# Two buffers for gathered token rows, and compression weights requested ahead of a wait, in a hybrid decoder step

### Which function is being tuned?

```python
def nsa_compress(rows, pe, w1, w2):
    ...
    blocks = (rows[:, idx] + pe).reshape(bsz, n_cmp, CMP_LEN * d)
    return jax.nn.gelu(blocks @ w1) @ w2
...
    gate = jnp.einsum('nk,nke->ne', top_w, jax.nn.one_hot(top_i, N_EXPERTS, dtype=f32))
    h = jax.nn.silu(jnp.einsum('nd,edf->nef', xt, w_gate)) * jnp.einsum('nd,edf->nef', xt, w_up)
    y = jnp.einsum('nef,efd->nd', h * gate.astype(h.dtype)[..., None], w_down)
...
    return layer_norm(DEEPNORM_ALPHA * x + moe(x, w_router, w_gate, w_up, w_down), ln_g[1], ln_b[1])
```

### Which lines change?

The token rows get two buffers, the even tiles' at `R_X` and the odd tiles' 5 D behind it (tiles from 20 on use the first alone). A token gather waits for the gather before it to land, and for the tile before that to be turned and scaled, in place of the tile just before it. GpSimd's turns 1 to 15 are written out; the loop keeps those from 16 on, and the table of stored counts, read by a register load in each turn, becomes arithmetic on the turn's number. In SyncE's queue the four small loads of the compression (position rows and second weights) move ahead of the wait for the convolution, and its two large weight matrices ahead of the store of the convolution's last rows.

```diff
@@ -509,7 +509,6 @@
         gate2 = more(TOP_K, TILES)
         e_cmp = more(MAX_GENERAL, NE - 1)[0:1]
         e_f = more(T_TRIPS + 1)[0:1]
-        stored_by = at(R_X + 3 * D, NG * 2, GROUP).bitcast(I32)[0:1]
         partner_vals = ge_tile.rearrange("p c s -> p (c s)")[:, 0:TOP_K * TILES * NSL].rearrange("p (c s) -> p c s", s=NSL)
         no_partner, idx_a = more(NSL), more(NSL)
         last_row = more(1)
@@ -517,7 +516,8 @@
         EW = KD * 2 * F + F // P * D
         R_EW = [R_WO + 2 * D + i * EW for i in range(N_EW)]
         assert R_EW[1] == R_WO + KD * D and R_EW[2] <= R_UV
-        x_slot = at(R_X, D)
+        X_STEP = 5 * D
+        assert 6 * D == X_STEP + D
         xT_slot = at(R_X + 2 * D, KD, P)
         y_slot = at(R_X + 4 * D, D)
         sil = at(R_X + 6 * D, F)
@@ -526,6 +526,13 @@
         N_AX = 5
         partner_rows, last_partners, z_row, out_row = [at(R_W + (N_AX + i) * D, D) for i in range(4)]
         squares = at(R_X + D, D)
+
+        def x_slot(t):
+
+            if isinstance(t, int):
+                return at(R_X + (t % 2 * X_STEP if t < STATIC else 0), D)
+            odd = (t % 2) * ((t + (64 - STATIC)) // 64 * -1 + 1)
+            return arena[:, bass.ds(odd * X_STEP + R_X, D)]
 
         def scaled_x(t):
 
@@ -867,17 +874,16 @@
 
             sp.wait_ge(v_ready, TILES)
             store(gmlp_v_s[0].rearrange("b t h d -> (b t) (h d)"), uv[0:NS, NT, GW:2 * GW])
+            for c in range(2):
+                sp.dma_start(pe_rows[:, c * DH:(c + 1) * DH], nsa_cmp_pe[0, c]).then_inc(cmp_w_in, 16)
+                sp.dma_start(cmp_w2[:, c, :], nsa_cmp_w2[0, c]).then_inc(cmp_w_in, 16)
             sp.wait_ge(z_used, 12)
+            for c in range(2):
+                sp.dma_start(cmp_w1[:, c], nsa_cmp_w1[0, c].rearrange("(l p) n -> p l n", p=2 * DH)
+                             ).then_inc(cmp_w_in, 16)
             for f in range(2):
                 fs = slice(f * P, f * P + P)
                 store_slow(conv_p[0, 0, :, fs].rearrange("j p -> p j"), z_p[:, f, SEQ:SEQ + 2], conv_p_stored)
-
-
-            for c in range(2):
-                sp.dma_start(cmp_w1[:, c], nsa_cmp_w1[0, c].rearrange("(l p) n -> p l n", p=2 * DH)
-                             ).then_inc(cmp_w_in, 16)
-                sp.dma_start(pe_rows[:, c * DH:(c + 1) * DH], nsa_cmp_pe[0, c]).then_inc(cmp_w_in, 16)
-                sp.dma_start(cmp_w2[:, c, :], nsa_cmp_w2[0, c]).then_inc(cmp_w_in, 16)
             sp.wait_ge(rows_cleared, 1)
             sp.wait_ge(sh_parts, 6)
             for b in range(2):
@@ -1078,21 +1084,20 @@
             pool.memset(nsa_shift, 0.0).then_inc(rows_cleared, 1)
 
 
-            def gather_x1(col, n):
+            def gather_x1(col, n, t):
 
                 pool.tensor_copy(tok_now[:], slot_tok[:, col]).then_inc(tok_set, 1)
                 pool.wait_ge(x1_stored, 16 * TILES)
                 pool.wait_ge(tok_set, n)
-                pool.indirect_dma_start(x_slot[:], None, x1_dram,
+                pool.indirect_dma_start(x_slot(t if isinstance(t, int) else STATIC), None, x1_dram,
                                         bass.IndirectOffsetOnAxis(ap=tok_now[:], axis=0)).then_inc(xs_in, 16)
 
-            def gather_partner(dst, col, n, used):
+            def gather_partner(dst, col, n, used, own=0):
 
                 if isinstance(n, int):
                     stored = 16 * (n + (n % GROUP == MIXED))
                 else:
-                    stored = pool.value_load(stored_by[:].rearrange("o g t -> o (g t)")[:, bass.ds(n, 1)],
-                                             min_val=16, max_val=16 * MAX_SLOTS)
+                    stored = pool.to_reg(n * 16 + 16 * own)
                 if used is not None:
                     pool.wait_ge(partner_used, used)
                 pool.tensor_copy(partner_now[:], partner_of[:, col]).then_inc(partner_set, 1)
@@ -1114,36 +1119,40 @@
                                         ).then_inc(y_stored, 16)
 
             pool.wait_ge(slots_ready, 1)
-            gather_x1(slice(0, 1), 1)
+            gather_x1(slice(0, 1), 1, 0)
             last = last_tile(pool)
             slot_rows = y_dram.rearrange("s p d -> (s p) d")
 
             def next_x(t):
 
-                pool.wait_ge(xs_turned, t * 2 + 2)
-                pool.wait_ge(ax_ready, t + 1)
-                gather_x1(bass.ds(t + 1, 1), t + 2 if isinstance(t, int) else pool.to_reg(t + 2))
+                pool.wait_ge(xs_in, t * 16 + 16)
+                if not isinstance(t, int) or t > 0:
+                    general = (t + (64 - STATIC)) // 64
+                    pool.wait_ge(xs_turned, (t + general) * 2)
+                    pool.wait_ge(ax_ready, t + general)
+                gather_x1(bass.ds(t + 1, 1), t + 2 if isinstance(t, int) else pool.to_reg(t + 2), t + 1)
 
             last_slot, last_token = pool.to_reg(NSL * P - 1), pool.to_reg(TOK - 1)
             before, before2 = last_tile(pool, 1), last_tile(pool, 2)
             next_x(0)
-            pool.iota(stored_by[:], pattern=[[16 * GROUP, NG * 2], [16, GROUP]], base=0, channel_multiplier=0
-                      ).then_inc(pool_step, 1)
-            pool.wait_ge(pool_step, 12)
-            pool.iota(stored_by[:, 0:NG, MIXED:MIXED + 1], pattern=[[16 * GROUP, NG], [16, 1]], base=16 * (MIXED + 1),
-                      channel_multiplier=0).then_inc(pool_step, 1)
             next_x(1)
             next_x(2)
             pool.wait_ge(indices_ready, 1)
             pool.memset(partner_rows[:], 0.0).then_inc(pool_step, 1)
             pool.memset(last_partners[:], 0.0).then_inc(pool_step, 1)
-            pool.wait_ge(pool_step, 15)
+            pool.wait_ge(pool_step, 13)
             next_x(3)
             gather_partner(partner_rows[:], slice(1, 2), 1, None)
-            with pool.Fori(1, last - 2) as n:
+            def turn(n):
+
                 next_x(n + 3)
-                gather_partner(partner_rows[:], bass.ds(n + 1, 1), n + 1, n)
+                gather_partner(partner_rows[:], bass.ds(n + 1, 1), n + 1, n, own=1)
                 store_finished(out_row[:], bass.ds(n, 1), n)
+
+            for n in range(1, STATIC - 4):
+                turn(n)
+            with pool.Fori(STATIC - 4, last - 2) as n:
+                turn(n)
             next_x(last + 1)
             arrived = pool.to_reg(before * 16)
             gather_partner(partner_rows[:], bass.ds(before, 1), before, before2)
@@ -1435,7 +1444,7 @@
                 act.wait_ge(xs_in, t * 16 + 16)
                 if freed is not None:
                     act.wait_ge(z_done, freed)
-                nc.scalar.activation(scaled_x(t), x_slot[:], ACT.Copy, scale=ALPHA).then_inc(ax_ready, 1)
+                nc.scalar.activation(scaled_x(t), x_slot(t), ACT.Copy, scale=ALPHA).then_inc(ax_ready, 1)
 
             def copy_rows(n):
 
@@ -2106,12 +2115,13 @@
 
 
 
-            def turn_slots(n_in):
-
-                pe.wait_ge(xs_in, n_in)
+            def turn_slots(t):
+
+                pe.wait_ge(xs_in, t * 16 + 16)
+                rows = x_slot(t if isinstance(t, int) else STATIC)
                 for k in range(KD):
                     ins = nc.tensor.transpose(psum[4 + k // 4][:, (k % 4) * P:(k % 4 + 1) * P],
-                                              x_slot[:, k * P:(k + 1) * P], ident[:])
+                                              rows[:, k * P:(k + 1) * P], ident[:])
                     if k % 4 == 3:
                         ins.then_inc(xs_turned, 1)
 
@@ -2172,7 +2182,7 @@
 
             def slot_tile(t):
                 gate_up(t)
-                turn_slots(t * 16 + 32)
+                turn_slots(t + 1)
                 if isinstance(t, int) and t > 0:
                     down_loaded(t - 1)
                 if not isinstance(t, int) or t > 0:
@@ -2185,7 +2195,7 @@
 
             pe.wait_ge(slots_ready, 1)
             last = last_tile(pe)
-            turn_slots(16)
+            turn_slots(0)
             for t in range(STATIC - 1):
                 gate_up_loaded(t)
                 slot_tile(t)
```

### What did one profiled run look like?

The page is one execution under the profiler, slowest core; times in us unless marked ns, Lnnn a source line. Parts: engine busy times, 40 slices in busy tenths (PEclk is TensorE's granted clock), DMA queues, the critical chain, the costliest instruction groups (busy, mean ns, idle before and its releaser), DMA issues.

```text
span 1142.7 us, 14414 instructions
## 1 busy us (share of the span) xinstructions
PE 1040.9 (91%) x4838; PEld 555.5 (49%) x4838; DVE 463.5 (41%) x993; ACT 379.4 (33%) x715; POOL 114.8 (10%) x186
## 2 busy tenths in 40 slices
PE   7999999999999978999999989999368999898990
PEld 6745755444556634345545544444263444443340
DVE  3111334325755541243134413332750346464664
ACT  0101333445632323544342201111102445463662
POOL 4100000000000010000000000000001144333342
PEclk9999999999999998999999979999659999999995
DMA  8301542252212232112751262211139998969641
GB/s 251 108 28 52 180 142 81 72 181 73 65 65 74 74 43 76 37 38 38 74 148 56 82 234 74 74 47 55 65 122 377 318 321 268 366 239 357 244 154 67
DMA packets 117956, 154.90 MB, mean 136 GB/s; under 512 B 29034, under 2 KB 91818, under 8 KB 117866
## 3 DMA queue, kind: packets, MB, share of 16 engines
q1 hardware_dynamic: 92778, 103.98, 29.8%
q10 hardware_dynamic: 16224, 29.65, 7.3%
q0 software_dynamic: 8896, 20.47, 5.0%
HBM read 136.32 MB, written 49.58 MB: 163 GB/s over the span
## 4 chain that ended last, share of the span: by engine, by line
PE 66%; DMA 13%; DVE 6%; issue 4%; SPq 4%; ACT 4%; POOL 1%; ACTq 0%; POOLq 0%; DVEq 0%
PE psum_all L1527 19%; PE psum_all L2050 10%; PE psum_all L1643 7%; PE psum_all L1598 5%; DMA arena<-slot_rows,partner_now 4%; DMA arena<-x_scratch,tok_now 3%; PE psum_all L1674 3%; PE psum_all L1708 3%; PE psum_all L2141 3%; DMA slot_rows<-arena 2%; PE psum_all L1732 2%; SPq L812 1%; SPq L815 1%; PE psum_all L1671 1%; DMA arena<-in_w_out 1%
## 5 line engine op out<-in xcount | busy, mean ns | idle before, releaser
L1527 PE MATMUL psum_all<-arena 128*128 128x512 f32 (+7 forms) x800 | 231.3, 460 | 0.7 <-DMA arena<-in_w_in 0.7
L1527 PEld LDWEIGHTS psum_all<-arena 128*128 128x128 f32 (+1 forms) x800 | 128.5, 179 | 89.9 <-issue 63.2
L2050 PE MATMUL psum_all<-arena 128*128 128x512 f32 (+1 forms) x288 | 121.0, 603 | 0.5 <-DMA arena<-in_w_out 0.5
L2141 PE MATMUL psum_all<-arena 128*128 128x512 f32 (+1 forms) x256 | 116.0, 607 | 1.1 <-ACT arena L1431 0.8
L1183 ACT ACTIVATE psum_all<-psum_all,neg_max 128x128 f32<-128x128 f32 (+7 forms) x96 | 65.6, 683 | 105.0 <-DVE neg_max L2313 104.6
L1643 PE MATMUL psum_all<-arena 128*128 128x384 f32 (+1 forms) x288 | 92.5, 474 | 0.0
L2050 PEld LDWEIGHTS psum_all<-arena 128*128 128x128 f32 (+1 forms) x288 | 51.1, 187 | 64.2 <-issue 63.2
L2141 PEld LDWEIGHTS psum_all<-arena 128*128 128x128 f32 x256 | 48.7, 195 | 57.4 <-issue 57.4
L1643 PEld LDWEIGHTS psum_all<-arena 128*128 128x128 f32 x288 | 53.2, 190 | 35.9 <-issue 6.5
L2313 DVE TENSOR_REDUCE neg_max<-psum_all 128x1 f32<-128x128 f32 (+7 forms) x96 | 65.1, 719 | 1.7
L2158 PE MATMUL psum_all<-arena 128*128 128x512 f32 (+1 forms) x128 | 61.5, 626 | 1.1 <-ACT arena L1472 1.1
(11 more groups left out here) (444 smaller groups left out, 1382.0 us busy)
## 6 DMA issues: line engine op xcount, KB each, us to landing
slot_rows<-slot_rows ACTq DMA_DIRECT2D x9, 2048.0 KB, 8.6
arena<-in_w_exp_gate SPq DMA_DIRECT2D x16, 1024.0 KB, 10.1
arena<-in_w_exp_up SPq DMA_DIRECT2D x16, 1024.0 KB, 13.7
arena<-in_w_exp_down SPq DMA_DIRECT2D x16, 1024.0 KB, 11.4
slot_rows<-arena ACTq DMA_DIRECT2D x19, 512.0 KB, 6.4
arena<-in_x_prompt SPq DMA_DIRECT2D x16, 512.0 KB, 4.3
arena<-in_w_in SPq DMA_DIRECT2D x2, 2048.0 KB, 11.6
arena<-in_cache_nsa_kv SPq DMA_DIRECT2D x64, 64.0 KB, 1.8
```

The source lines that it names most:

```text
L1527: ins = nc.tensor.matmul(row_bank(j)[p0:p0 + n, 0:cn], xT[:, k, tok0(t):tok0(t) + n], wv[:, k, c0:c0 + cn], start=(k == 0), stop=(k == KD ...
L2050: ins = nc.tensor.matmul(psum[2 * (t % 2) + i][p0:p0 + n, :], lhs, wo[:, k, i * 512:(i + 1) * 512], start=(k == 0), stop=(k == KD - 1), ti ...
L2141: ins = nc.tensor.matmul(psum[0][:], xT_slot[:, k, :], w, start=(k == 0), stop=(k == KD - 1))
```

### What were the times without the change?

| | |
|---|---|
| median of 3 runs (lowest to highest) | 1145.82 us (1143.35 to 1146.14) |
| profiled execution: its time, its span | 1144.46 us, 1142.7 us |
| TensorE (PE) busy | 1040.9 us, 91% of the span |
| VectorE, ScalarE, GpSimd busy | 463.5, 379.4, 114.8 us |
| PE busy, 424 to 434 us | 1.07 of 10.00 us |
| PE busy, 870 to 1115 us | 230.04 of 245.00 us, granted clock 0.98 |
| PE's waits for gathered token rows, 870 to 1145 us | 13.7 us, 6 waits, longest 4.3 |
| token gather, issue to landing | 7.1 us (median of 22) |
| store of slot rows, issue to landing | 6.4 us (median of 19) |

### Did it help?

The kernel now needs 1.6% less time.

The changed kernel takes 1127.89 us (median; 1126.84 to 1130.02) against 1145.98 us of the kernel before on the same chip: a ratio of 0.9841, 95% interval 0.9819 to 0.9862. The other 2.2 us are that the profiled execution before took 1.5 us less than its median and the one after 0.7 us more.

What follows compares the result with a forecast made beforehand. TensorE was taken to set the time in both places, so only its idle time counted: 1145.8 - 6 (compression weights) - 4 (token rows) = 1136 us, range 1129 to 1143.

Steps and rivals of the forecast that it cites:

- the two places: The compression weights' loads, forecast to save 6 us, and the expert stage's token rows, forecast to save 4 us.
- The step on why the weights came late: SyncE's queue: one position-row load held it for 9.51 us behind the first weight matrix, so the six loads left late.
- The term for the loads: Compression weights: 6 to 8.9 us of TensorE's 8.93 us idle time goes, 0 to 3 taken back; net 6 us.
- late cache pages: Convolution rows stored behind the matrices delay the 32 cache pages by 5 to 12 us; 9 us would be free.
- The term for the token rows: Expert stage: waits in the first turns and perhaps 2 us of smaller stalls go; net 4 us.
- the three large stalls stay: Expert stage: stalls behind mixed tiles mostly stay, as a second buffer leaves the order of GpSimd's queue alone.

### Why was the prediction wrong?

The forecast was 1136 us, 1129 to 1143; the kernel takes 1127.89 us. The direction and the two places were right, both terms were too small or made of the wrong parts, and the range stopped 1.1 us too high.

**The main cause: two scattered stores stood ahead of the compression weights in SyncE's queue.** Sending the matrices ahead of them gave 10.7 of the 15.9 us by the spans. The stores write the last two convolution rows, 1.0 KB each, by an access pattern that steps over single values, and landed 9.0 us after issue, where stores of 64 KB of the same kernel took 2.1 us (DMA issues of the kernel before: times issued, KB each, median us from issue to landing):

```profile
out<-arena SPq DMA_DIRECT2D x4, 64.0 KB, 2.1
...
out<-arena SPq DMA_DIRECT2D x2, 1.0 KB, 9.0
```

While they and the first matrix were under way the DMA engines were 0.58 and 0.66 busy at 46 and 77 GB/s; with the matrices ahead they moved 179 and 173 GB/s. Putting all six loads ahead of the store, with none ahead of the wait for the convolution, gave 1135.09 us against 1148.02 us before. With the four small loads moved far ahead, the kernel took 1147.53 us with the matrices behind the store, no gain, and 1135.01 us with them ahead of it: the order of matrices and store alone made the difference. That it is the scattering which makes these stores slow is not shown by a run of its own, as none wrote the same rows in one piece. The Trainium skill, page DMA: Bandwidth & Descriptors, section Rules for kernel authors, says that a non-contiguous last dimension becomes one descriptor for each element; the 9.0 us for two stores of 1.0 KB agree. The Trainium skill, same page, section Queues, rings and completion order, says that each DMA engine takes its descriptors in ring order; that agrees with matrices that land a median of 17.2 us after issue behind the store (small loads moved) and 7.6 us ahead of it (the kernel after).

**The step on why the weights came late failed.** The prediction read the 9.51 us of one small load in the queue as what held the second matrix. That load was waiting itself. With the small loads out of the way the matrices took 12.33 us to leave, and TensorE's idle time stayed: 10.89 us, against 8.93 and 10.90 us in two executions with the old order. The forecast of a gain held by luck, because the change also moves the matrices ahead of the store.

**The term for the loads was mis-sized: 6 us forecast, 10.7 us measured** (with the reordered loads alone, span against span; 13.0 us by the medians, 1148.02 and 1135.01 us). It allowed for a landing at 425 to 428 us, so 6 to 8.9 us; in fact all 8.93 us for which TensorE stood idle ahead of the position rows went. It left out the clock: after the idle time TensorE was granted 0.50, its 1.2 GHz level, and did in 3.3 us what took 1.8 us at full clock (from the position rows to the next turn, 433.70 to 437.00 before, 425.18 to 426.99 after). The windows view before and after, over the same stretch of time (length in us, busy time of PE, PEld, DVE, ACT and POOL, granted clock, DMA share, GB/s):

```profile
433.70:437.00 3.30, 3.30 (x11) 1.13 (x12) 1.38 (x5) 0.00 (x0) 0.00 (x0) 0.50 0.03 5
```

```profile
433.70:437.00 3.30, 3.30 (x22) 1.20 (x20) 0.82 (x2) 2.69 (x7) 0.00 (x0) 1.00 0.06 13
```

And it took back 0 to 3 us for late cache pages: they start only 3.0 us later (440.03 against 437.06), where 5 to 12 us had been estimated, and TensorE turns the first of them at 483.85 without a wait.

**The term for the token rows was nearly right in size (4 us forecast; in the changed kernel the expert stage is 4.9 us shorter), but made of other parts.** Forecast were about 2.3 us in the first turns, 0.3 us one tile on, and perhaps 2 us from smaller stalls by written-out turns, which add up to 4.6 us rather than 4. The first three tiles alone gave 4.9 us (41.28 us from the routing sums to the third tile's turn before, 36.35 us after): 1.26 us before the second tile's token rows, 2.21 us that TensorE waited for ScalarE's and VectorE's work behind them, and the next tile's matmuls at full clock, 7.11 us at a granted clock of 1.00 in place of 8.62 us at 0.82, a mean of the levels of 1.2 and 2.4 GHz. The smaller stalls for token rows did go (0.29, 0.48 and 2.00 us before, none after), but as much came at other places: 1.43 us of waiting for VectorE behind the first mixed tile, and 3.33 us in place of 1.08 us for ScalarE near the stage's end. So the stage from the third tile on is as long as it was, 265.4 us. With the change's token gathers and the old order of the loads it was 2.3 us shorter there, which one execution does not settle. With a single buffer put back into the changed kernel, and the written-out turns kept, the first tiles take 41.78 us again, so the second buffer carries their gain. That kernel took 1132.21 us, and the intervals of the medians are too wide to rule out a small share of the written-out turns.

**That the three large stalls stay was right, and the reason only half.** They were laid to GpSimd's queue, in which the next token gather stands behind the wait for a mixed tile's stored rows; they were 2.49, 4.15 and 4.33 us and are 2.92, 4.26 and 4.23 us after the change. With that gather ahead of the wait, the waits for token rows fell from 11.4 to 1.8 us, but the kernel took 1126.82 us, an interval that overlaps the change's own: TensorE then waited 8.6 us for VectorE (1.4 us before that move), which stands behind the partner rows, gathered after the same wait. Two chains of nearly the same length hang on the stored rows, and freeing one of them gave no certain gain.

Not tried: a shorter wait for the mixed tile's rows, a buffer for the partner rows as well, and the convolution rows stored in one piece.

### What carries over to other kernels?

A transfer that seems to hold a queue may itself be held: look at what was issued ahead of it, above all at small scattered stores, and send large loads that are waited for ahead of them. Price a TensorE stall with the low clock behind it, from rows at both clocks. A second buffer pays where the buffer's reuse is the wait that ends last; behind a store that two chains need, freeing one of them can just show the other, as it did here.

### What did the runs show of the hardware that was not expected?

With two stores of 1.0 KB, scattered by single values, ahead of them, two weight matrices took 12.33 us to leave the queue, and 2.21 us with the stores behind; in the kernel before, the DMA engines were 0.58 and 0.66 busy at 46 and 77 GB/s in that stretch. A stall of 8.93 us cost TensorE about 1.5 us more at a granted clock of 0.50 (3.3 us of work that takes 1.8 us at 1.00), and 3.5 us of idle time in two pieces at the start of the expert stage were followed by another 1.5 us over the next tile's sixteen matmuls, at 0.82 (8.62 us against 7.11 us).
